# Heads of three chunks and x1 turned by DMA, x1's norm weights on GpSimd, bias rows kept once, xi products behind the mixing

## The diff under test

The gated heads of chunks 0 to 2 and x1 of every chunk are turned by DMA from the queue of SyncE; chunk 3's heads stay on TensorE. The gain g_ple, a factor per partition in the turned tile before, is multiplied in ahead of the turn by GpSimd, from a row copied over the partitions, so that VectorE writes x1 once, in f32. The bias rows are 128 wide and read four times over by a broadcast operand. VectorE does the products with xi behind the mixing's evictions. In the first chunk of `d_st` both halves use seven merged tiles before either uses the last. In the queue of SyncE the ring loads are spread anew, in the first supertile differently from the others; new waits guard the reused buffers.

```diff
@@ psum_groups: the groups "rt" of chunks 0 to 2 and "dt" are gone; d 0..3, then e 0..3
...
-        browr = sb("browr", [128, 4, 512], BF16)
+        browr = sb("brow", [128, 4, 128], BF16)
@@ TensorE
                 if dt == MERGE_ORDER[0]:
-                    for c in range(NCH):
-                        h.wait_ge(*evac("rt", s, c))
+                    for c in range(NCH - 1):
+                        h.wait_ge(tr_r[c], 16 * (s + 1))
+                    h.wait_ge(*evac("rt", s, NCH - 1))
...
             def d_st(s, c):
+                if c == 0:
+                    for hf in range(2):
+                        h.wait_ge(*slot_in(s, B_WO + hf))
+                    o = [claim("d", s, c, 0), claim("d", s, c, 1)]
+
+                    for hf, tiles in ((0, MERGE_ORDER[:7]), (1, MERGE_ORDER[:7]), (0, MERGE_ORDER[7:]), (1, MERGE_ORDER[7:])):
+                        for kt in tiles:
+                            if hf == 0:
+                                h.wait_ge(*evac("or", s, kt))
+                            ins = h.matmul(o[hf], lhsT=mergedT[:, kt, chunk(c)], rhs=blk(B_WO + hf)[:, kt, :],
+                                           start=(kt == MERGE_ORDER[0]), stop=(kt == MERGE_ORDER[7]))
...
-            def d_tr(s, c):
-                h.wait_ge(*evac("d", s, c, 0))
-                h.wait_ge(*evac("d", s, c, 1))
-                transposes(("dt", s, c), hp_x1(s, c), 8)
...
             def e_st(s, c):
-                h.wait_ge(*evac("dt", s, c))
+                h.wait_ge(tr_x[c], 16 * (s + 1))
...
-                    h.matmul(o, lhsT=ones2[:], rhs=browr[:, g, :], start=True, stop=False)
+                    h.matmul(v3(o, 4, 128), lhsT=ones2[:], rhs=browr[:, g, :].unsqueeze(1).to_broadcast([128, 4, 128]), start=True, stop=False)
...
-                    if c >= 1:
-                        ret_t(s, c - 1)
...
-                d_st(s, 0)
-                d_st(s, 1)
-                d_tr(s, 0)
-                d_st(s, 2)
-                d_tr(s, 1)
-                d_st(s, 3)
-                d_tr(s, 2)
-                e_st(s, 0)
-                d_tr(s, 3)
-                e_st(s, 1)
-                e_st(s, 2)
-                e_st(s, 3)
+                for c in range(NCH):
+                    d_st(s, c)
+                for c in range(NCH):
+                    e_st(s, c)
@@ ScalarE, a_cp
+                    if c == 1 or c == 3:
+                        h.wait_ge(tr_r[(c + 1) // 2], 16 * s)
@@ VectorE
             def dst(s, c):
                 h.wait_ge(xr_in[c], 16 * (s + 1))
-                if s + 1 < nst:
-
-                    h.wait_ge(tr_h[c], 16 * (s + 1))
...
-                    h.tensor_tensor(out=hp_x1(s, c)[:, half(hf)], in0=bank[k][:], in1=Xr[:, c, half(hf)], op=ALU.add)
                     h.tensor_tensor(out=Xr[:, c, half(hf)], in0=bank[k][:], in1=Xr[:, c, half(hf)], op=ALU.add).then_inc(bank_evac[k], 1)
...
-                for c in range(NCH):
-                    qx(s, c)
                 for dt in range(8):
                     mix(s, dt)
+                for c in range(NCH):
+                    qx(s, c)
@@ GpSimd
+            def x1_gain(s, c):
...
+                if s + 1 < nst:
+
+                    h.wait_ge(tr_h[c], 16 * (s + 1))
+                for hf in range(2):
+                    h.wait_ge(*evac("d", s, c, hf))
+                    h.tensor_tensor(out=hp_x1(s, c)[:, half(hf)], in0=Xr[:, c, half(hf)], in1=gple[:, half(hf)], op=ALU.mult).then_inc(x1_done, 1)
...
                 for c in range(NCH):
+                    x1_gain(s, c)
                     rstd(st_d[:, c], "d", s, c, d_rstd)
@@ SyncE
+            def turn_rn(s, c):
+                if s > 0 and c == 0:
+                    h.wait_ge(*full("or", s - 1, 3))
+                for j in range(2):
+                    h.wait_ge(*evac("rr", s, c, j))
+                h.dma_start_transpose(out=retT[:, :, chunk(c)], in_=hp_rn(s, c)).then_inc(tr_r[c], 16)
+
+            def turn_x1(s, c):
+                i = 4 * s + c
+                if i >= 3:
+                    h.wait_ge(*full("ep", (i - 3) // 4, (i - 3) % 4, 1))
+                h.wait_ge(x1_done, 2 * i + 2)
+                h.dma_start_transpose(out=v3(H1T[:, i % 3], 8, 128), in_=hp_x1(s, c)).then_inc(tr_x[c], 16)
...
             for s in range(nst):
-                release(5)
+
+                release(2 if s == 0 else 5)
                 for c in range(NCH):
                     turn_qk(s, c)
-                release(7)
+                release(10 if s == 0 else 7)
                 if s + 1 < nst:
                     for c in range(NCH):
                         load_x(s + 1, c)
-                release(4)
+                release(1)
+                for c in range(NCH - 1):
+                    release(1)
+                    turn_rn(s, c)
                 for c in range(NCH):
                     load_xr(s, c)
-                release(2)
+                release(0 if s == 0 else 2)
                 if s + 1 < nst:
                     for c in range(NCH):
                         turn_h(s + 1, c)
-                release(6)
+                release(2)
+                for c in range(NCH):
+                    turn_x1(s, c)
+                release(6 if s == 0 else 4)
```

More of the change, by code:

```diff
@@ L87, in psum_groups @@
             take(("rk", s, c, 1))
-            if c >= 1:
-                take(("rt", s, c - 1))
             which, d0 = MG_PLAN[c]
@@ L97, in psum_groups @@
             take(("o" + br, s, dt))
[L98 to L108, removed]
+        for c in range(NCH):
+            take(("d", s, c, 0))
+            take(("d", s, c, 1))
+        for c in range(NCH):
+            for hf in range(2):
+                take(("eg", s, c, hf))
+                take(("ep", s, c, hf))
     return out
@@ L152, in build_program @@
     cstab_d = nc.dram_tensor("cstab", [8, 128, 3 * 4 * 64], F32, kind="ExternalInput").ap()
+    gple_d = nc.dram_tensor("gplerow", [128, D], F32, kind="ExternalInput").ap()
     ident_d = nc.dram_tensor("ident", [128, 128], F32, kind="ExternalInput").ap()
@@ L171, in build_program @@
         ident = sb("identb", [128, 128], BF16)
+        gple = sb("gple", [128, D], F32)
         wsT = sb("wsT", [128, 512], BF16)
         ones2 = sb("ones128", [128, 128], BF16)
-        browr = sb("browr", [128, 4, 512], BF16)
+        browr = sb("brow", [128, 4, 128], BF16)
         mh = sb("mh", [128, 8], F32)
@@ L219, in build_program @@
         tr_q, tr_h = sems("tr_q", 4), sems("tr_h", 4)
+        tr_x, x1_done, gp_in = sems("tr_x", 4), sem("x1_done"), sem("gp_in")
+        tr_r = sems("tr_r", 3)
         cs_in = sems("cs_in", 2)
@@ L288, in build_program @@
         GMIX = cpk[:, C_GMIX:C_GPLE]
-        GPLE = cpk[:, C_GPLE:C_END]
         bs2, hi2f, lo2f, hi2 = F2[0:2, 0, :], F2[0:2, 1, :], F2[0:2, 2, :], Bp[0:2, 0, :]
@@ L398, in outp_r @@
                 if dt == MERGE_ORDER[0]:
-                    for c in range(NCH):
-                        h.wait_ge(*evac("rt", s, c))
+                    for c in range(NCH - 1):
+                        h.wait_ge(tr_r[c], 16 * (s + 1))
+                    h.wait_ge(*evac("rt", s, NCH - 1))
                 projT(("or", s, dt), retT, b, dt % 4)
             def d_st(s, c):
+                if c == 0:
[8 more added lines that the diff above has]
+                                           start=(kt == MERGE_ORDER[0]), stop=(kt == MERGE_ORDER[7]))
+                        if tiles == MERGE_ORDER[7:]:
+                            done(ins, "d", s, c, hf)
+                    return
                 for hf in range(2):
-                    w = blk(B_WO + hf)
-                    if c == 0:
-                        h.wait_ge(*slot_in(s, B_WO + hf))
                     o = claim("d", s, c, hf)
                     for i, kt in enumerate(MERGE_ORDER):
-                        if c == 0 and hf == 0:
-                            h.wait_ge(*evac("or", s, kt))
-                        ins = h.matmul(o, lhsT=mergedT[:, kt, chunk(c)], rhs=w[:, kt, :], start=(i == 0), stop=(i == 7))
+                        ins = h.matmul(o, lhsT=mergedT[:, kt, chunk(c)], rhs=blk(B_WO + hf)[:, kt, :], start=(i == 0), stop=(i == 7))
                     done(ins, "d", s, c, hf)
-            def d_tr(s, c):
-                h.wait_ge(*evac("d", s, c, 0))
-                h.wait_ge(*evac("d", s, c, 1))
-                transposes(("dt", s, c), hp_x1(s, c), 8)
             def e_st(s, c):
@@ L665, in rope_add @@
                 h.wait_ge(*evac("qk", s, c, j))
+                if s > 0 and c > 0 and j == 0:
+                    h.wait_ge(tr_x[c - 1], 16 * s)
                 h.tensor_tensor(out=hp_rot(s, c)[:, half(j)], in0=Fp[:, c, 0:512], in1=Fp[:, c, 512:1024], op=ALU.add).then_inc(rope_done, 1)
@@ L748, in ret_a @@
                     hs = slice(hd * 256, (hd + 1) * 256)
+                    if c == 3 and hd == 0:
+                        h.wait_ge(tr_r[0], 16 * (s + 1))
```

(28 more changed lines are left out.)

## The program it belongs to

```python
h = rms_norm(x, g_mixer)
q, k, v, ret_gate, su, sv, sgu_gate, merge_ret, merge_sgu = split(h @ w_in)   # 1024 -> 8192
# branch A: rotary(q), rotary(k); 4 heads; chunks of 128 positions
ret = inner((Q K^T * D) V) + cross((Q * xi) state);  state = K^T (V * zeta) + gamma^C state
ret = unit_norm(ret per head) * silu(ret_gate)
# branch B: within chunks of 128, 4 groups
sgu = gelu(su) * (Ws_causal @ unit_norm(gelu(sv)) + bs) * silu(sgu_gate)
merged = sigmoid(merge_ret) * (ret @ w_ret_out) + sigmoid(merge_sgu) * (sgu @ w_sgu_out)
x = x + merged @ w_out                                                       # this is x1
x = x + sigmoid(rms_norm(x, g_ple) @ w_ple_gate) * (p @ w_ple_proj)
return rms_norm(x, g_final)
```

## Baseline

| what | value |
|---|---|
| time, median of 3 runs | 3113.61 us (3111.44 to 3465.3) |
| the profiled execution: time / span of the slowest core | 3109.23 / 3107.7 us |
| TensorE busy | 2943.5 us, 95% |
| VectorE / ScalarE / GpSimd busy | 1748.1 / 1024.6 / 566.0 us |
| TensorE transposes (L346) | x1056, 82.4 us busy |
| GpSimd 128x512 f32 addition (L939) | 1270 ns each |
| VectorE x1 in bf16 (L797) | x128, 88.2 us |
| DMA turn of q/k, issue to landing: shortest / median / longest | 3.1 / 5.7 / 26.4 us |
| the one issued at 1095.8 us, just behind a ring load | 6.9 us |
| ring load, 1 MB, issue to landing | 7.3 us median |
| mean granted TensorE clock of the cores | 0.984 to 0.986 |

### One profiled run, no edit

How to read it: one execution, slowest core, us unless ns; L and a number is a source line. 1 busy time by engine, 2 the same in 40 slices (tenths; PEclk the granted TensorE clock), 3 DMA queues, 4 the chain that set the end, 5 groups by cost and what they waited for, 6 DMA issues and landing times.

```text
span 3107.7 us, 48158 instructions; the slowest of 8 cores (3100.4 to 3107.7 us)
## 1 busy us (share of the span) xinstructions
PE 2943.5 (95%) x15264; PEld 1417.8 (46%) x15264; DVE 1748.1 (56%) x3650; ACT 1024.6 (33%) x1584; POOL 566.0 (18%) x821
## 2 busy tenths in 40 slices
PE   4695999999999999999999999999999999999996
PEld 2242454544444444444544444454444444444453
DVE  3243556464764646466574655646476464646655
ACT  1121333333334233333333333333333423333331
POOL 2011203030130302113030120302013030211302
PEclk9897999999999999999999999999999999999998
DMA  9899666665765666676675666566576666667652
GB/s 223 177 203 224 176 202 176 192 189 168 207 195 184 190 181 175 182 207 176 184 201 170 187 176 205 176 189 193 168 208 188 185 190 182 179 177 208 175 159 94
DMA packets 222775, 576.82 MB, mean 186 GB/s; under 512 B 141250, under 2 KB 141250, under 8 KB 170180
## 3 DMA queue, kind: packets, MB, share of 16 engines
q1 hardware_dynamic: 207268, 510.26, 57.1%
q0 software_dynamic: 15264, 63.48, 9.3%
HBM read 512.37 MB, written 58.72 MB: 184 GB/s over the span
## 4 chain that ended last, share of the span: by engine, by line
PE 90%; DMA 5%; DVE 2%; issue 1%; SPq 1%; POOL 0%; DVEq 0%; ACT 0%; POOLq 0%; ACTq 0%
PE bank L340 40%; PE bank L332 28%; PE bank L433 7%; PE bank L413 6%; PE bank L346 2%; DMA ring<-wall 2%; PE bank L439 2%; DMA cpk<-cpack 1%; DMA wsc<-ring 1%; PE bank L370 1%; PE bank L371 1%; PE bank L379 1%; SPq L1031 1%; DMA hT<-Hp 1%; PE bank L474 1%
## 5 line engine op out<-in xcount | busy, mean ns | idle before, releaser
L332 PE MATMUL bank<-ring,hT 128*128 128x512 bf16 x4096 | 899.7, 380 | 43.7 <-DVE gu L707 43.2
L340 PE MATMUL bank<-hT,ring 128*128 128x512 bf16 x4096 | 902.4, 379 | 0.9 <-DMA ring<-wall 0.9
L332 PEld LDWEIGHTS bank<-ring,hT 128*128 128x128 bf16 x4096 | 399.5, 98 | 523.8 <-issue 49.8
L340 PEld LDWEIGHTS bank<-hT,ring 128*128 128x128 bf16 x4096 | 398.1, 98 | 470.3 <-issue 1.4
L533 ACT ACTIVATE junk<-Xr 128x1024 bf16<-128x1024 f32 x128 | 135.0, 1055 | 531.8 <-DVE Xr L798 452.6
L980 POOL TENSOR_TENSOR st_rs<-st_rs,mh 128x4 f32<-128x4 f32 x64 | 64.8, 1012 | 1104.9 <-DVE st_rs L744 1104.9
L714 DVE TENSOR_TENSOR Bp<-bank,cpk 128x512 bf16<-128x512 f32 x64 | 43.9, 686 | 380.4 <-PE bank L356 380.4
L413 PE MATMUL bank<-ring,mergedT 128*128 128x512 bf16 x1024 | 236.6, 385 | 22.3 <-DMA ring<-wall 17.7
L340 PE MATMUL bank<-gu,ring 128*128 128x512 bf16 x1024 | 238.3, 381 | 6.0 <-DMA ring<-wall 4.3
L433 PE MATMUL bank<-ring,h1T 128*128 128x512 bf16 x1024 | 241.9, 379 | 0.0
L340 PE MATMUL bank<-retT,ring 128*128 128x512 bf16 x1024 | 234.8, 380 | 0.0
(11 more groups left out here) (83 smaller groups left out, 3228.3 us busy)
## 6 DMA issues: line engine op xcount, KB each, us to landing
ring<-wsc SPq DMA_DIRECT2D x360, 1024.0 KB, 7.3
Fp<-x SPq DMA_DIRECT2D x64, 512.0 KB, 12.2
Xr<-x SPq DMA_DIRECT2D x64, 512.0 KB, 10.6
out<-Xr POOLq DMA_DIRECT2D x64, 512.0 KB, 7.7
ring<-wall POOLq DMA_DIRECT2D x24, 1024.0 KB, 20.8
wsc<-ring SPq DMA_DIRECT2D x24, 1024.0 KB, 16.3
cs<-cstab SPq DMA_DIRECT2D x16, 384.0 KB, 8.7
pT_sb<-pT POOLq DMA_DIRECT2D x16, 256.0 KB, 4.2
```

What stands on the lines that cost most here:

```text
L332: ins = h.matmul(o, lhsT=hv[:, kt, chunk(c)], rhs=w[:, kt, :], start=(kt == 0), stop=(kt == 7))
L340: ins = h.matmul(o, lhsT=w[:, kt, chunk(m)], rhs=src[:, kt, :], start=(kt == 0), stop=(kt == 7))
```

## Forecast, written ahead of the run

The prediction took TensorE to bound the kernel, except in the first supertile. From 3114 us it took 50 for transposes, 18 for waits and 10 for the first supertile, and added 7 for delay: 3043 us, 8 times in 10 between 3022 and 3078.

## On the chip

Change in run time: -0.72%.

The changed kernel takes 3090.43 us, the kernel before 3112.31 us in the same series: ratio 0.9928, interval 0.9908 to 0.9947. It is faster, but by 22 us where 70 were forecast, and outside the range of 3022 to 3078 us. The profiled execution took 3090.43 us with a span of 3088.7 us.

What follows compares the result with a forecast made beforehand.

Steps and rivals of the forecast that it cites:

- the first supertile, counted as 10 us won: First supertile: the 29.9 us wait behind the xi products goes, but DMA is full and seven slow turns are added; 10 us won.
- The strongest way to the other side: One in-order queue for turns, ring loads and stores: TensorE waits 5 us per supertile, 15 more in the first; about 3135 us.
- The transposes off TensorE: Every supertile: seven of eight groups of transposes leave TensorE, 0.45 us each, 7 x 0.45 x 16 = 50 us saved.
- The mixing and the last merged tile: 15 supertiles: waits of 0.9 us after the mixing and 0.3 us in the first output projection go, 18 us saved.
- The turns' delay in the later supertiles: Chunk 2's heads, turned behind a ring load, land after 6.9 us with no slack; 0.5 us charged in each supertile, 7 us.
- The x1 turns had their slack: Output projection, 13.8 us: first residual turn starts some 6 us in and lands after a median 5.7 us, leaving 2 us.
- The DMA share: Mid-kernel: seven added transposes at 2 us each raise the DMA share from 0.65 to 0.73; ring loads stay ahead.

## Looking back

### Why the prediction was wrong

**The step that failed: the first supertile, counted as 10 us won.** It lost 28 us between the slowest cores, 317.8 to 345.9 us, 25 of them before its retention starts. The main cause is the four DMA turns of q and k there, which the change puts behind two stores of weights instead of five, and behind one new load; the forecast had no term for either. On the slowest core they held the queue of SyncE for 66.68 us, against 27.44 us on the slowest core before, and DMA fell to 26 GB/s from 100 to 120 us. A cast load under way took 48.4 us to land, and TensorE waited 33.62 us for it. The stores behind the turns came late, and the cast loads that wait for the stores too, one by 56.96 us; this and a second slow load cost TensorE 14.6 us more in three waits. The start of the first supertile's retention follows the time of the turns from core to core of that one execution, and so does its end, but for the last core:

| queue time of the four turns, us | 30.6 | 31.6 | 55.4 | 57.7 | 65.8 | 67.5 | 69.7 | 66.7 |
|---|---|---|---|---|---|---|---|---|
| its retention starts, us | 157.9 | 163.5 | 181.9 | 186.0 | 197.3 | 199.3 | 202.1 | 197.1 |
| first supertile ends, us | 296.3 | 302.1 | 320.5 | 324.3 | 333.6 | 332.8 | 335.2 | 345.9 |

The last column, the slowest core, took 149 us from the retention's start to the end, 10 us more than any other. There the four turns of the next input held the queue for 38.45 us, the longest of the eight; that this is the reason is not shown.

With the turns alone put back behind five stores, the kernel took 3055 to 3075 us (median 3058, inside the forecast range), its turns 32 to 35 us on every core, its first supertile at most 307.0 us. That is 10.8 us less than before: the term I had counted, but for the old place of the turns. The 32 us between 3090 and 3058 are not the price of the place, as the two were timed in different series. In the series of the 3058, the kernel with early q/k turns and the added turns on TensorE in the first supertile took 3073 and 3078 us. But on another chip the changed kernel itself took 3055 to 3069 us, and its ratio (0.9845 to 0.9881) overlaps that of the turns put back (0.9817 to 0.9873).

The early place is only half of it. The kernel before with nothing but the early turns kept its time (ratio 0.9983, turns of 22 to 36 us, first supertile at most 308 us), and with the early turns and the 512 KB load of the gain row at 40 us it became slower (1.0045, turns of 31 to 65 us). The load moves the turns from 74 to 76 us to 76 to 79 us. The later issue alone does not make the crawl: with the gain row loaded behind them, a core that issued its turns at 78.7 us held the queue for 34.7 us.

**I read the first supertile as a sum of bytes and waits.** I saw that DMA was full there, and that a wait of 29.9 us behind the xi products would go, and set one against the other. That wait did go, and 33.62 us for weights took its place. Where everything stands in one queue in order, and loads wait for stores in it, a transfer costs at least the time that it holds the queue. The longest landing of a q/k turn before, 26.4 us against a median of 5.7, was in the table of the kernel before, and it was the row to ask: what happens when four such turns stand ahead of the stores? The strongest way to the other side did name one queue for turns and stores, with 15 us in the first supertile; the mechanism was there, at half its size and with no share in the likeliest case.

**Not the added turns, though they bring a wait.** The rival cause was seven more DMA turns, of heads and x1, in a full first supertile. With those on TensorE in the first supertile alone the kernel took 3073 to 3078 us, and a core whose q/k turns took 55.9 us ended its first supertile at 321.8 us; with them on DMA, a core with 55.4 us ended it at 320.5. On DMA the turn of chunk 0's heads held the queue for over 20 us there, and TensorE waited 24 to 31 us on every core for heads that had to wait for it. That wait stands largely in the place of others for weights and x1: the kernel with the q/k turns put back had it too, 27 to 30 us, and still ended its first supertile by 307 us.

**The transposes off TensorE: right.** Forecast 0.45 us for each of seven groups, 50 us in all; TensorE's busy time fell by 48.4 us.

**The mixing and the last merged tile: right.** Of TensorE's waits in the 15 later supertiles 13.3 and 4.6 us were forecast to go, and went. With the xi products put back ahead of the mixing, 13.1 to 14.7 us of wait came back, by core.

**The turns' delay in the later supertiles: right in kind, too small.** I charged 7 us for the turn of chunk 2's heads. New waits were 20.5 us on the slowest core: 10.7 us for that turn, 6.1 us for VectorE's writing of heads and 3.7 us for the retention gate; the second supertile had 3.1 us more for a weight load. On the eight cores the wait for that turn was 10.7 to 16.4 us. The turns of heads landed after 5.9 to 8.5 us, median 6.8, as priced from one of 6.9; what was too small was the wait that this leaves. A later supertile takes 181.20 us instead of 184.32; over 15 that is 47 us where the sum had 58. These terms (47 of transposes, 18 and 1 of waits gone, 24 of new ones) give 42 or 43, and some 4 us of the gain are not traced. The x1 turns had their slack, as forecast: no wait for them after the first supertile.

**The DMA share: too high.** I took 2 us of 16 engines for a turn, from the time that four hold the queue, and forecast a rise from 0.65 to 0.73; the same mid-kernel stretch (1000 to 1180 us) shows 0.67. The queue's share of the span went from 57.1 to 60.2%: (0.602 x 3088.7 - 0.571 x 3107.7)/112 = 0.76 us for each of the 112 added turns. A mid-kernel turn holds the queue longer than it fills the engines. The Trainium skill, in "Advanced Engine Details and Errata", X-Bar Transpose (TRN2), says that transposing DMAs are as fast as regular ones. Mid-kernel the trace agrees roughly: four turns, 1 MB in all, held the queue for 8.06 us, and a ring load of 1 MB landed after 7.3 us. In the first supertile four turns took 66.68 us, where the kernel before moved some 200 GB/s over that supertile, and there the measurement decides.

**How much is luck.** The changed kernel spreads: 3089 to 3090 us in the first series, 3067 to 3085 in a second and 3055 to 3069 in a third, these two on different chips, where the kernel before stayed between 3107 and 3116 in all three. In the third my range held it, and in the second in two of three runs, but the step that failed is no better for it. What the crawl takes depends on the core, the execution and perhaps the chip. Open stays why a core crawls and its neighbour not, and how much the load of the gain row does in the changed kernel itself: issued behind the turns it gave 3063 and 3065 us on one chip, with no run of the changed kernel beside it, but beside the changed kernel on another the intervals overlapped (0.9843 against 0.9863). Its effect on the time is shown only in the kernel before. For the turns there is more. Over all profiled executions with the early turns and the load ahead of them, they took 44 us or more on 19 cores of 48; with the early turns and no load ahead, on none of 24 (longest 37.7 us). Cores of one execution do not count as so many trials. Also open is why the kernel with the xi products ahead, timed at 3079 to 3082 us, crawled less than the first profile.

### What to carry to other kernels

Price the start of a kernel by itself. Where DMA is full and one queue carries transfers that others wait for, ask of each entry how long it holds the queue and what stands behind it, and not how many bytes it has; and try DMA turns on both sides of the transfers that feed the bottleneck: here the early place alone brought the first supertile from 311 to 318 us down to 304 to 308, and with one more load ahead of it up to 336. Look at the spans of all cores too: here a stage ended at 296 us on one core and 346 us on another, and the time is that of the unlucky core. Before two kernels that collide by chance are compared, run both in one series.

### What the runs showed of the hardware

- Four DMA turns issued among cast loads and stores held their queue for 44 to 70 us on some cores and for 22 to 41 us on others. From 100 to 120 us the former moved 23 to 81 GB/s at a DMA share of 0.72 to 1.49, the latter 110 GB/s and more. Loads under way landed late as well: two cast loads of the slowest core took 48.4 and 52.5 us, against 20.8, the median before.
- Cores that run the same program on the same chip differ in this in one execution: turns of 30.6 us on core 3 and 69.7 us on core 1.
- In the kernel before with early turns, a 512 KB load issued 35 us or more ahead of them was enough to change it: ratio 0.9983 without, 1.0045 with.
